# Sliding attention with the bias as a factor, stationary probabilities and turned outputs

### What is the reference?

```python
# 16 query heads, 2 key/value heads, head size 64, blocks of 128 queries
kb, vb = band(k), band(v)                 # previous block + own block: 256 keys
s = einsum('bnqhgd,bnkhd->bnhgqk', qb, kb) * 64 ** -0.5
s = s + rel_bias[:, bucket]               # depends on query - key alone, per head
s = where(mask, s, -inf)                  # causal, window of 128
p = softmax(concatenate([s, sink]))[..., :-1]   # sink: one logit per head
out = einsum('bnhgqk,bnkhd->bnqhgd', p, vb)
# later: merged = g_a * (y_mla @ w_o_mla) + g_b * (out @ w_o_swa); then w_o and a squared-ReLU MLP
```

### What was edited?

The bias is no longer added by TensorE in every round. Before the loop it is reversed once, exponentiated and stored as bf16 `ebias`; in a round VectorE multiplies the exponentials by it. An exponential takes two banks (1024 columns) at once. In the values product the probabilities are stationary (128x128) and 64 columns of values and one of ones move, so that the last of the 65 output columns is the sum, which now has queries on partitions. VectorE adds the sink, takes the reciprocal and normalises; TensorE turns the result back with an identity, and VectorE copies it to `yswa`. The copy of `between`'s output goes from VectorE to ScalarE.

```diff
-        Ps = [V(32768 + i * 1024, BF16, 512) for i in range(8)]
-        rs4 = [V(40960 + i * 2048, F32, 512) for i in range(4)]
+        Ps = [[V(32768 + i * 4096 + sel * 2048, BF16, 1024) for sel in range(2)] for i in range(2)]
+        ebias = V(40960, BF16, 2 * 16 * 128, [2, 16, 128])
...
+            def flip_bias(part):
+                sel, gg = part // 2, part % 2
+                for q in range(2):
+                    pb = 4 + 2 * (part % 2) + q
+                    if part >= 2:
+                        pe.wait_ge(*win_act.at(("ebias", part - 2)))
+                    else:
+                        pe.wait_ge(*(win_dve.at(("kh", q)) if part == 0 else win_act.at(("vh", q))))
+                    pe.wait_ge(*ld_anti.at(0))
+                    pe.wait_ge(*ld_bias.at(0))
+                    ins = mm(PS(pb)[:, :], lhsT=antiI, rhs=bias8[:, sel, 8 * gg + 4 * q:8 * gg + 4 * q + 4, :], start=True, stop=True)
+                ins.then_inc(*win_pe.mark(("flip", part)))
+
+            for part in range(4):
+                flip_bias(part)
+                qs_first(3, (1, 3, 0, 2)[part])
...
-                        pb = 2 * sel + gg
-                        if r > 0:
-                            pe.wait_ge(*win_act.at(("exp", r - 1, pb)))
                         rp = slice(64 * gg, 64 * gg + 64)
-                        mm(PS(pb)[:, :], lhsT=kt[rp, qc], rhs=qsT[half][rp, 0:4, qc], start=True, stop=False)
-                pe.wait_ge(*ld_anti.at(0))
-                pe.wait_ge(*ld_bias.at(0))
-                for sel in range(2):
-                    for gg in range(2):
-                        h0 = 8 * gg + 4 * half
-                        mm(PS(2 * sel + gg)[:, :], lhsT=antiI, rhs=bias8[:, sel, h0:h0 + 4, :], start=False,
-                           stop=True).then_inc(*win_pe.mark(("sc", r, 2 * sel + gg)))
+                        ins = mm(PS(2 * sel + gg)[:, :], lhsT=kt[rp, qc], rhs=qsT[half][rp, 0:4, qc], start=True, stop=True)
+                    ins.then_inc(*win_pe.mark(("sc", r, sel)))
...
             def win_values(r):
                 n = r % 16
-                ab = 4 + r % 2
-                pe.wait_ge(*(win_dve.at(("y", r - 2)) if r >= 2 else win_dve.at(("kh", r))))
+                if r >= 1:
+                    pe.wait_ge(*win_dve.at(("y", r - 1)))
+                else:
+                    pe.wait_ge(*win_act.at(("ebias", 2)))
+                pe.wait_ge(*win_pool.at("ones"))
                 for sel in range(2):
                     vt = (vprev, vs)[sel]
+                    pe.wait_ge(*win_dve.at(("mul", r, sel)))
                     for gg in range(2):
-                        pe.wait_ge(*win_act.at(("exp", r, 2 * sel + gg)))
-                        rp = slice(64 * gg, 64 * gg + 64)
-                        ins = mm(PS(ab)[rp, :], lhsT=vt[:, n, rp], rhs=Ps[4 * (r % 2) + 2 * sel + gg],
-                                 start=sel == 0, stop=sel == 1)
+                        for i in range(4):
+                            ins = mm(PS(4 + gg)[:, 65 * i:65 * i + 65], lhsT=Ps[r % 2][sel][:, 512 * gg + 128 * i:512 * gg + 128 * i + 128],
+                                     rhs=vt[:, n, 65 * gg:65 * gg + 65], start=sel == 0 and i == 0, stop=sel == 1 and i == 3)
                 ins.then_inc(*win_pe.mark(("val", r)))
-                pe.wait_ge(*(win_dve.at(("sum", r - 1)) if r >= 1 else win_act.at(("vh", 0))))
-                for sel in range(2):
-                    lhs1 = hones if (n == 0 and sel == 0) else ones_bf[:, 0:64]
-                    for gg in range(2):
-                        rp = slice(64 * gg, 64 * gg + 64)
-                        ins = mm(PS(6)[rp, :], lhsT=lhs1, rhs=Ps[4 * (r % 2) + 2 * sel + gg], start=sel == 0, stop=sel == 1)
-                ins.then_inc(*win_pe.mark(("one", r)))
+
+            def win_turn(r):
+                pe.wait_ge(*win_dve.at(("y", r)))
+                pe.wait_ge(*(win_dve.at(("yT", r - 1)) if r >= 1 else win_act.at(("ebias", 3))))
+                for i in range(4):
+                    ins = mm(PS(6)[:, 128 * i:128 * i + 128], lhsT=ys[r % 2][:, i, :, :], rhs=ident_bf, start=True, stop=True)
+                ins.then_inc(*win_pe.mark(("yT", r)))
 
             def between(r):
-                if r == 0:
-                    pe.wait_ge(*win_act.at(("vh", 1)))
-                else:
-                    pe.wait_ge(*win_dve.at(("btw", r - 1)))
+                pe.wait_ge(*win_act.at(("btw", r - 1) if r else ("ebias", 3)))
...
-            for r in range(33):
+            for r in range(34):
                 if r < 32:
                     win_scores(r)
                     between(r)
-                if r >= 1:
+                if 1 <= r <= 32:
                     win_values(r - 1)
+                if r >= 2:
+                    win_turn(r - 2)
...
+            def ebias_exp(part):
+                sel, gg = part // 2, part % 2
+                act.wait_ge(*win_pe.at(("flip", part)))
+                fn(out=ebias[:, sel, 8 * gg:8 * gg + 8, :], in_=psum_all[:, 2048 + 1024 * gg:3072 + 1024 * gg].rearrange(
+                    "p (a b) -> p a b", b=128), func=AF.Exp, scale=0.125).then_inc(*win_act.mark(("ebias", part)))
...
+            for r in range(32):
+                for sel in range(2):
+                    act.wait_ge(*win_pe.at(("sc", r, sel)))
+                    if r >= 2:
+                        act.wait_ge(*win_pe.at(("val", r - 2)))
+                    fn(out=Ps[r % 2][sel], in_=psum_all[:, 1024 * sel:1024 * sel + 1024], func=AF.Exp,
+                       scale=0.125).then_inc(*win_act.mark(("exp", r, sel)))
+                if r < 16:
+                    act.wait_ge(*win_pe.at(("qs", 1, r % 4, r // 4)))
+                    fn(out=qsT[1][:, r % 4, cols(r // 4)], in_=PS(7)[:, :], func=AF.Copy).then_inc(*win_act.mark(("btw", r)))
+                    if r % 4 == 3:
+                        win_act.value[("qs", 1, 3, r // 4)] = win_act.count
+                else:
+                    q = r - 16
+                    act.wait_ge(*win_pe.at(("gate", r)))
+                    fn(out=graw[:, 8 * (q // 8) + 4 * (q // 4 % 2) + q % 4, :], in_=PS(7)[:, :],
+                       func=AF.Copy).then_inc(*win_act.mark(("btw", r)))
...
+            def win_norm(r):
+                half = r // 16
+                acc = psum_all[:, 2048:3072].rearrange("p (g c) -> p g c", g=2)[:, :, 0:260].rearrange("p g (i b) -> p g i b", b=65)
+                rs = rs8[r % 2]
+                dve.wait_ge(*win_pe.at(("val", r)))
+                dve.wait_ge(*proj_act.at("esink"))
+                if r >= 2:
+                    dve.wait_ge(*win_dve.at(("y", r - 2)))
+                    dve.wait_ge(*win_pe.at(("yT", r - 2)))
+                tt(out=rs, in0=acc[:, :, :, 64], in1=esink.rearrange("p (g i) -> p g i", g=2)[:, :, 4 * half:4 * half + 4],
+                   op=ALU.add).then_inc(*win_dve.mark(("sum", r)))
+                dve.wait_ge(*win_dve.at(("sum", r)))
+                dve.e.reciprocal(out=rs, in_=rs).then_inc(*win_dve.mark(("inv", r)))
+                dve.wait_ge(*win_dve.at(("inv", r)))
+                tt(out=ys[r % 2].rearrange("p i g d -> p g i d"), in0=acc[:, :, :, 0:64],
+                   in1=rs.unsqueeze(3).broadcast_to([128, 2, 4, 64]), op=ALU.mult).then_inc(*win_dve.mark(("y", r)))
+
             for r in range(34):
+                if r < 32:
+                    half = r // 16
+                    for sel in range(2):
+                        dve.wait_ge(*win_act.at(("exp", r, sel)))
+                        dve.wait_ge(*win_act.at(("ebias", 3)))
+                        P = Ps[r % 2][sel].rearrange("p (g x) -> p g x", g=2)
+                        eb = ebias[:, sel, :, :].rearrange("p (g i) q -> p g (i q)", g=2)
+                        tt(out=P, in0=P, in1=eb[:, :, 512 * half:512 * half + 512], op=ALU.mult).then_inc(*win_dve.mark(("mul", r, sel)))
+                if 1 <= r <= 32:
+                    win_norm(r - 1)
                 if r >= 2:
                     half, n = (r - 2) // 16, (r - 2) % 16
-                    dve.wait_ge(*win_act.at(("inv", r - 2)))
-                    tt(out=yswa[:, 4 * half:4 * half + 4, 128 * n:128 * n + 128],
-                       in0=PS(4 + r % 2)[:, :].rearrange("p (a b) -> p a b", a=4),
-                       in1=rs4[(r - 2) % 4].rearrange("p (a b) -> p a b", a=4), op=ALU.mult).then_inc(*win_dve.mark(("y", r - 2)))
-                if r < 16:
-                    qs_copy(1, r % 4, r // 4, 7).then_inc(*win_dve.mark(("btw", r)))
-                    if r % 4 == 3:
-                        win_dve.value[("qs", 1, 3, r // 4)] = win_dve.count
-                elif r < 32:
-                    q = r - 16
-                    dve.wait_ge(*win_pe.at(("gate", r)))
-                    copy(out=graw[:, 8 * (q // 8) + 4 * (q // 4 % 2) + q % 4, :], in_=PS(7)[:, :]).then_inc(*win_dve.mark(("btw", r)))
-                if 1 <= r <= 32:
-                    half = (r - 1) // 16
```

(73 more changed lines are left out.)

### What does the profiler show before the change?

The page is one execution under the profiler, slowest core; times in us unless marked ns, Lnnn a source line. Parts: engine busy times, 40 slices in busy tenths (PEclk is TensorE's granted clock), DMA queues, the critical chain, the costliest instruction groups (busy, mean ns, idle before and its releaser), DMA issues.

```text
span 1323.8 us, 22766 instructions; the slowest of 8 cores (1317.5 to 1323.8 us)
## 1 busy us (share of the span) xinstructions
PE 1212.9 (92%) x8394; PEld 604.6 (46%) x8394; DVE 562.5 (42%) x875; ACT 637.6 (48%) x907; POOL 196.8 (15%) x173
## 2 busy tenths in 40 slices
PE   0479789888899999999899999999999999999997
PEld 0233456566566643333344444444444444444445
DVE  4176662645510134444422224654444443443357
ACT  1267788888899327776422224762013003102333
POOL 3000254410046020100433321010000000000000
PEclk9789799999999999999899999999999999999999
DMA  9992845130284214110552435187041214000015
GB/s 167 217 144 43 151 133 113 65 55 13 33 115 95 33 16 42 17 13 1 95 54 28 43 49 159 65 127 122 8 64 32 32 17 80 1 1 0 1 64 191
DMA packets 97514, 89.28 MB, mean 67 GB/s; under 512 B 37200, under 2 KB 83072, under 8 KB 97280
## 3 DMA queue, kind: packets, MB, share of 16 engines
q0 software_dynamic: 72640, 51.03, 28.7%
q1 hardware_dynamic: 24768, 36.81, 8.9%
HBM read 127.02 MB, written 8.41 MB: 102 GB/s over the span
## 4 chain that ended last, share of the span: by engine, by line
PE 79%; DVE 8%; issue 5%; DMA 3%; ACT 3%; another core or an unknown queue 1%; DVEq 0%; POOL 0%; ACTq 0%; SPq 0%; POOLq 0%
PE psb L964 17%; PE psb L983 16%; PE psb L903 6%; PE psb L675 5%; PE psb L911 4%; PE psb L785 4%; PE psb L936 4%; PE psb L459 2%; DMA arena<-xo 2%; PE psb L841 2%; PE psb L877 2%; DVE arena L1568 2%; PE psb L907 2%; PE psb L695 2%; PE psb L835 1%
## 5 line engine op out<-in xcount | busy, mean ns | idle before, releaser
L1186 ACT ACTIVATE arena<-psb 128x1024 bf16<-128x1024 f32 (+1 forms) x288 | 259.0, 1031 | 27.7 <-PE psb L675 16.8
L983 PE MATMUL psb<-arena 128*128 128x512 bf16 (+1 forms) x1088 | 222.5, 366 | 1.1 <-ACT arena L1287 1.1
L964 PE MATMUL psb<-arena 128*128 128x512 bf16 x1024 | 221.8, 379 | 0.0
L1287 ACT ACTIVATE arena<-psb 128x512 f32<-128x512 f32 x128 | 76.4, 597 | 300.6 <-PE psb L964 298.9
L675 PE MATMUL psb<-arena 128*128 128x512 bf16 (+3 forms) x640 | 177.1, 353 | 4.1
L983 PEld LDWEIGHTS psb<-arena 128*128 128x128 bf16 x1088 | 106.4, 98 | 116.4 <-issue 1.6
L964 PEld LDWEIGHTS psb<-arena 128*128 128x128 bf16 x1024 | 100.2, 98 | 120.8
L1760 DVE SCALAR_TENSOR_TENSOR arena<-psb,arena 128x512 f32<-128x512 f32 (+1 forms) x136 | 97.8, 719 | 111.3 <-PE psb L983 111.3
L1749 DVE TENSOR_TENSOR arena<-arena 128x512 bf16<-128x512 f32 x128 | 88.6, 692 | 130.1 <-ACT arena L1287 130.1
L695 PEld LDWEIGHTS psb<-arena 128*128 128x128 bf16 x2176 | 100.6, 98 | 54.8 <-issue 6.6
L695 PE MATMUL psb<-arena 128*128 128x65 bf16 x2176 | 113.2, 194 | 0.5 <-ACT arena L1186 0.5
(11 more groups left out here) (162 smaller groups left out, 1340.5 us busy)
## 6 DMA issues: line engine op xcount, KB each, us to landing
arena<-w_ff POOLq DMA_DIRECT2D x16, 1024.0 KB, 14.6
arena<-ada_w POOLq DMA_DIRECT2D x12, 1024.0 KB, 12.6
arena<-xo SPq DMA_DIRECT2D x16, 512.0 KB, 4.5
arena<-xo SPq DMA_DIRECT2D x4, 2048.0 KB, 8.3
out<-arena SPq DMA_DIRECT2D x12, 512.0 KB, 3.2
arena<-xo POOLq DMA_DIRECT2D x4, 1024.0 KB, 35.6
arena<-xs POOLq DMA_DIRECT2D x4, 1024.0 KB, 26.8
arena<-xs SPq DMA_DIRECT2D x8, 512.0 KB, 4.5
```

What stands on the lines that cost most here:

```text
L964: ins = mm(PS(ti % 4)[:, :], lhsT=w[:, kc, 128 * fl:128 * fl + 128], rhs=h2[:, kc, cols(g)], start=kc == 0, stop=kc == 7)
L983: ins = mm(PS(pb)[:, 0:w], lhsT=piece_view(i, [4, 1024])[:, kl % 4, 128 * m:128 * m + 128], rhs=u_[:, kl, c0:c0 + w], start=kl == 0, stop= ...
L1186: fn(out=dst, in_=src, func=AF.Exp, scale=SC_MLA).then_inc(*lat_exp.mark(k))
L1287: fn(out=rl_[ti % 2], in_=PS(ti % 4)[:, :], func=AF.Relu).then_inc(*ffn_act.mark(("relu", ti)))
```

### How long did it take before?

| | before |
|---|---|
| median of 3 runs | 1325.41 us (1324.06 to 1325.79) |
| profiled execution, its own time | 1325.69 us |
| its span on the slowest core | 1323.8 us |
| TensorE busy | 1212.9 us (92%) |
| ScalarE busy | 637.6 us (48%) |
| VectorE busy | 562.5 us (42%) |
| GpSimd busy | 196.8 us (15%) |
| mean granted clock of that core | 0.978 |

### What happened to the run time?

The changed kernel took 1286.4 us where the kernel before took 1324.8; by the runs that can be compared its time is 0.97 of the time before, interval 0.9683 to 0.9717.

What follows compares the result with a forecast made beforehand. TensorE was taken to bind the loop: 0.54 + 1.82 + 1.0 + 0.35 = 3.7 us a round, 32 rounds saving 20 us, less 2 before the loop, plus 1 to 2 from the tail: 1306 us, range 1296 to 1317.

Steps and rivals of the forecast that it cites:

- Direction and mechanism: Sliding-attention loop: TensorE binds, its groups sum to 3.7 us a round instead of 4.31, saving 20 us; faster, chance 0.88.
- the price of the sixteen values products: Loop round on TensorE: 16 products of 65 columns, each with a 128x128 load at 61 ns, taken as 1.0 us.
- The projection group: Loop round on TensorE: the eight projection matmuls stay at 1.82 us.
- Turning: Loop round on TensorE: four turning products, 0.25 us, plus 0.1 for one more change of group.
- A term that was left unsaid: Loop round: the new 3.7 us was set against the average 4.31, while the round shown was 4.22 us long.
- Other engines: Loop round: ScalarE 2.66 us, VectorE 3.0, about 3.4 with dependent waits, both under 3.7; some rounds may wait.
- The way to the other side: Loop: VectorE multiplies at 1.28 us, about 4.6 us a round, time 1335 us; slower, chance 0.08.
- Before and behind the loop: Eight bias products and gaps before the loop cost 2 us; the tail gives back 1 to 2.

### Why was the prediction wrong?

The main cause of the measured 40 us is that the four 512-column bias products left TensorE's list in a loop that TensorE binds. They took 0.87 us in each of 32 rounds, which is 28 us. With the bias put back on TensorE and the rest of the change kept, the kernel took 1308.7 us, 22.3 more, the loop on core 3 grew by 26.5 us, and the group reappeared at 0.87 us. With only the bias turned into a factor in the kernel before, and VectorE copying the projection's bank out before it normalises, the time fell from about 1325 to 1297.1 us. The remaining 11 us came with the new values product and the move of the projection's copy to ScalarE. The forecast had this cause with its right size and missed by what it charged for the new values product.

**Direction and mechanism: right.** The forecast was a sum of TensorE's groups per round. A round is that sum: scores 0.54, projection 1.73, values 0.49 and turning 0.32 make 3.08 us, and taking VectorE's multiplies away altogether moved neither the round nor, beyond the spread of runs, the time (1284.5 us).

**The step that failed: the price of the sixteen values products.** The forecast read one line of the latent attention, eight loads of a 128x128 block in 0.49 us, as 61 ns each, and so set 1.0 us for the sixteen. The sixteen values products took 0.49 us, 30 ns each. The term was twice too large, 0.5 us a round or 16 us of the 20 that the time lies below the forecast. The span of the load records was divided by eight, but it is no price: the first load starts at 335.08, 0.22 us ahead of the first product and still under the group in front, and the last one's own duration of 98 ns is counted in full. The trace of before had the right number beside it, in the starts of the products themselves, here in the latent stage:

```profile
335.30 0.40 PE L695 MATMUL psb<-arena 128*128 128x65 bf16 x8
...
335.54 0.59 PE L675 MATMUL psb<-arena 128*128 128x512 bf16 x2
```

Eight products occupy 0.24 us before the next group starts, 30 ns each; twice that is about the measured 0.49. The Trainium skill, in "TensorE: Matmul & The Clock Gate", section Back-to-back issue gap, gives columns / 2.4 + 2.5 ns, from which 29.6 ns follow for 65 columns as an estimate, and for 1 to 64 columns an issue floor of about 25 ns. The 30 ns here, and 25.6 ns in a run with 33 moving columns, agree with both. The same section says that this formula under-counts for streams of load and product pairs at small sizes, about 81 ns at 128 columns; these traces do not bear that out: 128-column products with a new block each came every 55.6 ns.

**Smaller terms.** The projection group took 1.73, not 1.82. It took 1.82 in every run in which the group behind it had 64-column weights, where the loads show 0.42 us of idle issue, and 1.73 where the new values product stands behind it and there is no such gap; the reason for the difference is inferred from this. It is 0.09 a round, 3 us. Turning was sized at 0.35 with its change of group and took 0.32. Together with the values this makes 3.71 - 3.08 = 0.63 a round, 20 us.

**A term that was left unsaid, and came out right.** The forecast subtracts a round without waits (3.7) from the measured mean of 4.31, though the groups before add up to 4.22. The difference was mostly a wait: from the start of the bias to the start of the projection it is 0.87 us in the round that begins at 540.37 us, but 1.00 on average over the rounds of core 3. In the round behind it the projection starts 1.10 us after the bias, just after VectorE has copied its bank out:

```profile
544.59 1.04 PE L841 MATMUL psb<-arena 128*128 128x512 bf16 x4
...
544.86 0.68 DVE L1617 CAST arena<-psb 128x512 bf16<-128x512 f32 x1
...
545.69 1.89 PE L785 MATMUL psb<-arena 128*128 128x512 bf16 x8
```

These 0.13 us a round, 4 us in all, went too. With the bias back on TensorE and the copy left on ScalarE the distance was 0.87 us in every round, which points to the move of the copy as what removed the wait.

**Other engines: right, and closer than it looked.** VectorE was put at 3.0 us a round, 3.4 with dependent waits; it takes 2.98 with them, so the 0.4 us added for waits did not come. The forecast that some rounds may wait for it did not come true. The margin is 0.1 us: with the projection's copy back on VectorE and all else as changed, the round went to 3.53 us and the kernel to 1300.1 us. The forecast counted the move of this copy but not what hangs on it: without the move, the faster values product brings nothing, since 1300.1 is above the 1297.1 us of the kernel before with the bias as a factor and the old values product.

**The way to the other side: not taken.** It would have been that VectorE's multiplies run at the 1.28 us of a scalar_tensor_tensor. A multiply of 1024 bf16 elements took 0.69 us. "VectorE: DVE Perf Modes" in the Trainium skill, section The perf-mode tier table, gives tensor_tensor in bf16 from SBUF its 2x tier, 1224 ns for 2048 elements; the 1.22 us row of the kernel before and the 0.69 us here agree.

**Before and behind the loop: nearly right.** The bias products ahead of it cost 1.8 us (2 were forecast), and the tail gave 2.1 back (1 to 2 forecast).

### What carries over to other kernels?

Price a group of short matmuls by the distance from its first start to the start of the next group. The span of its load records or its printed time is not the price: here the eight loads gave 61 ns and the printed time of the sixteen products 0.65 / 16 = 41 ns, for products that cost 30. Where TensorE binds, a term that it adds by matmul in every round can go to another engine, as the bias did as a factor behind the exponential, and is worth its whole group, but only as long as no other engine's sum, and no copy queued behind a slow wait, becomes longer than the new round: the same 0.87 us of saved matmul was worth 8 us in one order of VectorE's list and 28 in another.

### What was not expected of the hardware?

Products with a new 128x128 block each came every 30 ns with 65 moving columns and every 25.6 ns with 33, although one load record lasts 98 ns: halving the columns saved 15%. In the stage ahead of the loop, 128-column products with new blocks came 32 in 1.78 us (466.42 to 468.20 on core 2 after), 55.6 ns each. At the pace of the 512-column products (216 ns) 128 columns would take 54 ns, so there the columns set nearly all of the price. An exponential of 1024 columns over two banks took 1.02 us, and two in a row 1.94, against 2.06 for four of 512.
